# A hybrid attention layer on eight cores: the norm row loaded first, filler matmuls around its spreading, masks and part of the output issued by ScalarE

**Trace summary.** The page is one execution under the profiler, slowest core; times in us unless marked ns, Lnnn a source line. Parts: engine busy times, 40 slices in busy tenths (PEclk is TensorE's granted clock), DMA queues, the critical chain, the costliest instruction groups (busy, mean ns, idle before and its releaser), DMA issues.

```text
span 323.7 us, 4824 instructions; the slowest of 8 cores (318.8 to 323.7 us)
## 1 busy us (share of the span) xinstructions
PE 304.1 (94%) x1797; PEld 265.5 (82%) x1797; DVE 233.0 (72%) x441; ACT 208.2 (64%) x353; POOL 11.7 (4%) x28
## 2 busy tenths in 40 slices
PE   0889999999999999899999999999999999999992
PEld 0479988889988888788899998889999889778771
DVE  1578961669798967788688858658861457898994
ACT  3568865553664465857765667589672568896653
POOL 1020410000000001000000100000001000000000
PEclk9999899999999999999999999999998999998898
DMA  6667782132011320332413270503355006989901
GB/s 187 203 196 237 240 212 116 43 89 65 13 54 65 131 65 5 109 131 67 147 58 121 71 237 26 190 0 101 118 173 196 0 0 164 309 280 299 315 0 65
DMA packets 16232, 41.24 MB, mean 127 GB/s; under 512 B 1601, under 2 KB 7777, under 8 KB 16082
## 3 DMA queue, kind: packets, MB, share of 16 engines
q1 hardware_dynamic: 14976, 37.23, 36.3%
q0 software_dynamic: 1232, 3.72, 3.7%
q10 hardware_dynamic: 2, 0.00, 0.0%
HBM read 40.42 MB, written 0.52 MB: 127 GB/s over the span
## 4 chain that ended last, share of the span: by engine, by line
PE 81%; DVE 9%; ACT 4%; DMA 3%; issue 1%; POOL 0%; DVEq 0%; ACTq 0%; POOLq 0%
PE ps L558 20%; PE ps L560 19%; PE ps L559 19%; PE ps L768 6%; PE ps L737 6%; PE ps L725 3%; PE ps L724 3%; PE ps L578 2%; DVE wl L1013 2%; DMA table<-in_norm_g 2%; DMA table<-in_tab_wc 1%; PE ps L681 1%; PE ps L779 1%; DVE xl L1013 1%; DVE pt L1220 1%
## 5 line engine op out<-in xcount | busy, mean ns | idle before, releaser
L558 PE MATMUL ps<-wh,xh 128*128 128x256 f32 (+1 forms) x224 | 71.6, 319 | 2.0 <-DVE xl L1158 1.2
L559 PE MATMUL ps<-wl,xh 128*128 128x256 f32 (+1 forms) x224 | 69.9, 312 | 0.0
L560 PE MATMUL ps<-wh,xl 128*128 128x256 f32 (+1 forms) x224 | 69.8, 312 | 0.0
L1013 DVE TENSOR_TENSOR wl<-raw,wh 128x1024 fp32r<-128x1024 f32 x48 | 58.0, 1218 | 4.8 <-ACT wh L831 4.4
L831 ACT ACTIVATE wh<-raw 128x1024 fp32r<-128x1024 f32 x48 | 49.9, 1054 | 16.5 <-PE ps L560 14.0
L558 PE MATMUL ps<-xh,wh 128*128 128x512 f32 (+2 forms) x136 | 52.4, 385 | 0.0
L560 PE MATMUL ps<-xh,wl 128*128 128x512 f32 (+2 forms) x136 | 51.4, 378 | 0.0
L559 PE MATMUL ps<-xl,wh 128*128 128x512 f32 (+2 forms) x136 | 51.3, 377 | 0.0
L558 PEld LDWEIGHTS ps<-wh,xh 128*128 128x128 f32 x224 | 43.1, 192 | 5.5 <-DVE xl L1158 1.6
L560 PEld LDWEIGHTS ps<-wh,xl 128*128 128x128 f32 x224 | 43.1, 193 | 2.3
L559 PEld LDWEIGHTS ps<-wl,xh 128*128 128x128 f32 x224 | 43.2, 193 | 1.8
(11 more groups left out here) (209 smaller groups left out, 461.4 us busy)
## 6 DMA issues: line engine op xcount, KB each, us to landing
raw<-in_w_chunks SPq DMA_DIRECT2D x50, 512.0 KB, 4.4
xt<-in_x SPq DMA_DIRECT2D x8, 512.0 KB, 5.7
over_h<-in_w_chunks SPq DMA_DIRECT2D x6, 512.0 KB, 6.8
over_l<-in_w_chunks SPq DMA_DIRECT2D x6, 512.0 KB, 7.5
w<-in_w POOLq DMA_DIRECT2D x1, 1024.0 KB, 9.1
table<-in_tab_slc POOLq DMA_DIRECT2D x1, 512.0 KB, 3.8
table<-in_tab_dil POOLq DMA_DIRECT2D x1, 512.0 KB, 5.6
x_own<-in_x POOLq DMA_DIRECT2D x1, 512.0 KB, 3.9
```

What stands on the lines that cost most here:

```text
L558: nc.tensor.matmul(dst, lh, rh, start=first, stop=False, skip_group_check=True)
L559: nc.tensor.matmul(dst, lh, rl, start=False, stop=False, skip_group_check=True)
L560: return nc.tensor.matmul(dst, ll, rh, start=False, stop=last, skip_group_check=True)
L1013: nc.vector.tensor_tensor(low, given, high.bitcast(f32), ALU.subtract).then_inc(s_wl, 1)
```

**Starting point.**

- time, median of 3 runs: 323.86 us (323.57 to 324.53)
- the profiled execution's own time: 325.15 us
- its span on the slowest core (core 7): 323.7 us
- spans of all cores: 318.8 to 323.7 us
- granted TensorE clock, core 7: 0.978
- TensorE busy: 304.1 us, 94%
- VectorE busy: 233.0 us, 72%
- ScalarE busy: 208.2 us, 64%
- GpSimd busy: 11.7 us, 4%

**Reference program.**

```python
xn = rmsnorm(h, norm_g)                       # x * rsqrt(mean(x*x) + eps) * norm_g
proj = einsum('bsd,dc->bsc', xn, w_in)        # q, kv, gates, z of both branches, merge gates
o_nsa = nsa_attention(...) * silu(z_n)        # selected, window and compressed attention, 8 heads
o_dil = dilated_attention(...) * silu(z_d)    # three dilated patterns, 8 heads
merged = sigmoid(mg0) * (o_nsa @ w_br_nsa) + sigmoid(mg1) * (o_dil @ w_br_dil)
out = rmsnorm(h + merged @ w_out, final_g)
```

**Change tried.** The norm row is loaded by ScalarE's queue as its first instruction, into a row of the tile norm_gb. VectorE copies it in two halves into the zeroed table, and each of the two spreading matmuls waits for its own half. Thirteen matmuls of 128 columns (F) whose results nobody reads are put before, between and behind the first steps on TensorE. The first mask and the position rows behind it are issued by GpSimd once the row has been spread, and no longer after the seventh normed tile. The second and third mask are issued by ScalarE ahead of the exponentials of items 7 and 15, and no longer by GpSimd. ScalarE scales 384 instead of 512 columns of the output and issues their transfer itself. The order of the loads and of many steps is changed.

```diff
+OUT_ACT = 384
...
-NM0 GB Wl SQ0 Wh GC XT0 NM1 SQ1 Wl VN7:0 Wh XT1 VN7:1 SQ2 NM2 NM3 SQ3 VN3:0 E XT2 E VN3:1 SQ4 NM4 XT3 Wh E SQ5
...
+F F F NM0 F F F F GB Wl SQ0 F Wh F GC XT0 F F NM1 SQ1 F Wl F VN7:0 F Wh XT1 VN7:1 SQ2 NM2 NM3 SQ3 E VN3:0 XT2 E VN3:1 SQ4 NM4
+    XT3 Wh E Wl VN4:0 NM5 SQ5 Wl Wh GW VN4:1 XT4 SQ6 E VN5:0 VN5:1 SQ7 NM6 NM7 XT5 Wl Wh Q0:0 Wl Wh VN6:0 E VN6:1 XT6 XT7 Wl Wh
+    Wl Wh Q0:1 E Kslc.0:0 E Kslc.0:1 QE0 Kslc.1:0 E Wh QT0 Kslc.1:1 Wl VT:0 VT:1
+S0 E VTT N0 Ck.0:0 X0 Ck.1:0 VTE
...
-LOADS = "x0 w0 x1 w1 x2 x3 x4 w2 w3 x5 x6 x7 w4".split()
+LOADS = "x0 w0 x1 w1 x2 x3 w2 x4 x5 w3 x6 x7 w4".split()
...
-                for h in (1, 0):
-                    sp.wait_ge((s_fin_act, s_fin)[h], 1)
-                    sp.dma_start(out[:, h * HALF:(h + 1) * HALF], out_row[:, h * HALF:(h + 1) * HALF]).then_inc(s_out, 16)
+                sp.wait_ge(s_fin, 1)
+                sp.dma_start(out[:, OUT_ACT:D], out_row[:, OUT_ACT:D]).then_inc(s_out, 16)
...
-                pool.wait_ge(s_xn, NT - 1)
+                pool.wait_ge(s_spread, 2)
...
-                pool.wait_ge(s_max, STAT0[NH])
-                pool.dma_start(table[:, 0:WCOLS + CP], tab_wc_in).then_inc(s_tab, 16)
                 pool.wait_ge(s_s, FIRST_DIL)
                 pool.dma_start(qb[DH:AUG, :, :], slope_in[1]).then_inc(s_slope, 16)
-                pool.wait_ge(s_max, STAT0[FIRST_DIL])
-                pool.dma_start(table[:, :], tab_dil_in).then_inc(s_tab, 16)
...
-                    if step[0] == "GB":
-
-                        pe.wait_ge(s_g, 16)
+                    if step[0] == "F":
+                        nc.tensor.matmul(ps[:, 1, 0:P], mix_nsa[:, 0, 0:P], mix_nsa[:, 0, 0:P], start=True, stop=True)
+                    elif step[0] == "GB":
+
                         for b in range(2):
+                            pe.wait_ge(s_row, b + 1)
                             nc.tensor.matmul(ps[:, 4 + b, :], mix_nsa[:, 0, 0:P], table[:, b * HALF:(b + 1) * HALF],
                                              start=True, stop=True).then_inc(s_spread, 1)
...
-                            nc.scalar.activation(out_row[:, 0:HALF], out_row[:, 0:HALF], ACT.Copy, scale=fstat[:, 4:5]).then_inc(s_fin_act, 1)
+                            nc.scalar.activation(out_row[:, 0:OUT_ACT], out_row[:, 0:OUT_ACT], ACT.Copy, scale=fstat[:, 4:5]).then_inc(s_fin_act, 1)
+                            act.wait_ge(s_fin_act, 1)
+                            act.dma_start(out[:, 0:OUT_ACT], out_row[:, 0:OUT_ACT]).then_inc(s_out, 16)
...
-                act.wait_ge(s_zero, 1)
-                act.wait_ge(s_zero_dve, 1)
-                act.dma_start(table[0:1, :], norm_g.rearrange("(o d) -> o d", o=1)).then_inc(s_g, 16)
+                act.dma_start(norm_gb[0:1, :], norm_g.rearrange("(o d) -> o d", o=1)).then_inc(s_g, 16)
...
+                        if i == NH - 1:
+                            act.wait_ge(s_max, STAT0[NH])
+                            act.dma_start(table[:, 0:WCOLS + CP], tab_wc_in).then_inc(s_mask, 16)
+                        if i == FIRST_DIL - 1:
+                            act.wait_ge(s_max, STAT0[FIRST_DIL])
+                            act.dma_start(table[:, :], tab_dil_in).then_inc(s_mask, 16)
...
-                            nc.vector.tensor_scalar(out_row[:, HALF:D], out_row[:, HALF:D], fstat[:, 4:5], None, ALU.mult).then_inc(s_fin, 1)
+                            nc.vector.tensor_scalar(out_row[:, OUT_ACT:D], out_row[:, OUT_ACT:D], fstat[:, 4:5], None, ALU.mult).then_inc(s_fin, 1)
...
+                nc.vector.memset(eps[:, :], EPS).then_inc(s_warm, 1)
                 nc.vector.memset(table[:, HALF:T], 0.0).then_inc(s_zero_dve, 1)
-                nc.vector.memset(eps[:, :], EPS).then_inc(s_warm, 1)
+
+                dve.wait_ge(s_g, 16)
+                dve.wait_ge(s_zero, 1)
+                nc.vector.tensor_copy(table[0:1, 0:HALF], norm_gb[0:1, 0:HALF]).then_inc(s_row, 1)
+                dve.wait_ge(s_zero_dve, 1)
+                nc.vector.tensor_copy(table[0:1, HALF:T], norm_gb[0:1, HALF:T]).then_inc(s_row, 1)
...
-                            dve.wait_ge(s_tab, 16 * (i // NH + 1))
+                            dve.wait_ge(*((s_mask, 16 * (i // NH)) if i else (s_tab, 16)))
```

More of the change, by code:

```diff
@@ new lines @@
+S0 E VTT N0 Ck.0:0 X0 Ck.1:0 VTE
+S1 T0 L0 Wh N1 X1 Ck.1:1 E Wh Ck.0:1 E
+S2 PV0 Wh T1 Kwin.0:0 L1 N2 X2 Wl E Kwin.0:1
+S3 Wl T2 PV1 CHk:0 L2 CHk:1 N3 X3 Kwin.1:0 Kwin.1:1 E PV2 T3 L3
+S4 Wl E Cv.0:0 X4 Cv.0:1 PV3 N4 O1 T4
+S5 E Cv.1:0 Wh Cv.1:1 L4 N5 Wl
+S6 X5 Wh E Wl T5 X6 Wh Wh E L5 Wl N6 PV4 MG0:0 MG0:1 PV5 COk:0
+S7 T6 E COk:1 CHv:0 L6 X7 CHv:1 O3 N7 K1.0:0 O5 K1.0:1 E Wl E Wh T7
+S8 K1.1:0 PV6 Wh L7 X8 N8 K1.1:1 Wl E
+S9 L8 PV7 Wl T8 K0.0:0 COv:0 X9 E N9 O7
+S10 E Wh COv:1 K0.0:1 T9 X10 Wl Wh PV8 Wh L9 K0.1:0 N10 Wl Wh
@@ new lines @@
+S11 Q1:0 X11 Wl T10 N11 Wh PV9 Q1:1 L10 Wl K0.1:1 E O9
+S12 E T11 L11 V0.0:0 PV10 N12 Wl
+S13 X12 V0.0:1 Wl Wh T12 PV11 N13 X13 E V0.1:0 L12 V0.1:1 O11 T13
+S14 L13 PV12 X14 N14 E Z0:0 PV13 Wh Wl T14
+S15 L14 Wl Wh V0.2:0 X15 N15 Wl Z0:1 L15 Wh E T15 Wl PV14 V0.2:1 QT1 V0.3:0 Wh V0.3:1 QE1 E O13
+S16 Wl Z1:0 Wh Wh Wl PV15 Wl Wh E ZT0 X16 N16
+S17 Z1:1 T16 K2.0:0 E L16 K2.0:1 X17 O15 Wh N17 G0 PV16 ZT1 G1
+S18 E T17 X18 L17 N18 Wh Wl Wl Wh K2.1:0 K2.1:1 PV17
+S19 E T18 V1.0:0 V1.0:1 X19 Wh PV18 L18 N19 Wl E Wl T19 Wl Wh Wh
@@ new lines @@
+S20 MG1:0 V1.1:0 X20 Wl V1.1:1 E MG1:1 N20 V1.2:0 Wh E Wh T20 L19
+S21 Wl O17 PV19 V1.2:1 E Wl O19 X21 K3.0:0 E G2 L20 K3.0:1 K3.1:0 E Wh K3.1:1 V1.3:0 N21 Wl E Wh V1.3:1 Wh
+S22 T21 Wl PV20 BRnsa.0:0 X22 Wh L21 N22 E Wl BRnsa.0:1 PV21 O21 T22 Wh Wh X23
+S23 Wl Wl Wl Wh MG3:0 N23 MG2:0 Wh Wh Wh L22 Wl T23 Wh PV22 MG2:1 Wh Wh MG3:1 Wl Wl E PV23 BRdil.1:0 E Wl L23 Wl BRdil.0:0 Wl
+    Wl O23 Wh BRdil.0:1 G3 Wl BRdil.1:1 Wh Wh Wh BRnsa.1:0 MT0 TB Wl E BRnsa.1:1 Wl E Wh MT1 MT2 WO.1:0 ME0 E Wl ME1 Wl MT3 Wl
+    WO.0:0 WO.0:1 Wh Wh Wl WO.1:1 ME2 Wh Wl WO.0:2 ME3 Wl WO.0:3 Wl WO.1:2 WO.1:3 Wh Wh E E
@@ L269, in read_schedule @@
             steps.append((word, next(high if word == "Wh" else low)))
-        elif word in ("VTT", "VTE", "GW", "TB", "GB", "GC"):
+        elif word in ("VTT", "VTE", "GW", "TB", "GB", "GC", "F"):
             steps.append((word,))
@@ L278 @@
 SCHEDULE = read_schedule()
+assert SCHEDULE.index([step for step in SCHEDULE if step[0] == "U" and BANK[step[1]] == 1][0]) > max(
+    i for i, step in enumerate(SCHEDULE) if step[0] == "F")
 TURNS = [step for step in SCHEDULE if step[0] in ("QT", "T", "ZT")]
@@ L368, in program @@
         s_zero, s_zero_dve = sem("s_zero"), sem("s_zero_dve")
+        s_row, s_mask = sem("s_row"), sem("s_mask")
         s_g, s_ones, s_spread, s_table, s_const, s_ident, s_gpos, s_tab, s_aug, s_w1, s_w2 = (
```

**Forecast.** The prediction took TensorE to bound nearly the whole span; 2.5 us at the start, about 0.2 at the end and 0.2 from the second mask made 2.9 us, giving 321.0 us, range 319.0 to 323.2.

**After the run.** Faster: a run takes 0.75% less time than it did.

The kernel after took 321.69 us, median of its runs, against 324.19 us for the kernel before on the same chip. The ratio is 0.9925, with a 95% interval of 0.9899 to 0.9951, so it is 2.5 us faster (the interval is 1.6 to 3.3 us). In some executions, whatever the kernel, the four cores of one half of the chip run longer at a lower granted clock; ratios leave such executions out (here one of 357.26 us), and where every execution was one, as in four of the experiments, only the cores 0 to 3 are compared.

A forecast was written before the change was run, and what follows sets the result against it.

The forecast's parts named there:

- The landing of the row: Start: norm row, issued first about 0.9 us earlier, was to land after 4 to 5.7 us.
- the prediction's own bounds: Start: landing after 4 to 5.7 us plus about 0.5 us for a copy; spreading matmuls start at about 5.7 us.
- What the fillers do to the spreading: Start, TensorE: fillers bring the higher clock, so spreading takes 1.6 to 2.2 us instead of 3.77.
- Only a part is kept: Before TensorE closes up: later tiles, loads and casts take back some of 3.3 to 4.6 us; 2.5 us counted.
- The second mask: Stretch where the second mask is loaded: it may arrive sooner, but TensorE is busy there; 0.2 us.
- The end: After the last matmul: output transfers issued by two engines, with a shorter last ScalarE step, save about 0.2 us.
- The sum: Whole kernel: gains at the start, end and second mask total 2.9 us, giving 321.0 us.

**Why the prediction was right, and where a step of it was wrong.**

**The main cause.** The kernel got faster because the norm row is loaded as ScalarE's first instruction and no longer behind two clears of a table. With this one change made alone the kernel took 323.59 us against 326.02 us, a ratio of 0.9911 (0.9880 to 0.9942); the whole change has 0.9925 (0.9899 to 0.9951). On a second chip the slowest of the cores 0 to 3 fell from 321.8 to 319.6 us (medians of 11 and 8 executions) by the row alone. The rest of the change, taken together, adds nothing that these measurements show. The profile had it: at 7.23 us the token side was ready, and the first normed tile's second half started only at 11.35, behind a row that landed at 7.42 and a spreading of 3.77 us.

**The landing of the row was mis-sized.** The prediction let it land 4 to 5.7 us after its issue. It was there at 3.63 us, 2.8 us after its issue at 0.81 (2.2 to 3.0 us over the eight cores). In the kernel before the same 4 KB took 5.72 us, issued at 1.70 behind two transfers of 512 KB and beside a third. By the prediction's own bounds the matmuls would start at 5.3 to 7.0 us; it took 5.7 and gave no reason. The Trainium skill, page "DMA: Bandwidth & Descriptors", section "Anatomy of one DMA — SWDGE (gpsimd) path", gives a fixed cost of about 2.0 us for a transfer on GpSimd's queue; on ScalarE's queue, beside loads of 512 KB, the trace has 2.8 us here and 1.4 to 2.9 us with the row changed alone.

**What the fillers do to the spreading was mis-sized on the core that sets the time.** The prediction had the seven fillers ahead of it bring TensorE to its higher clock and the spreading shrink from 3.77 to 1.6 to 2.2 us. On core 7 it took 3.28 us. The direction was right: over the eight cores it took 1.88 (on two cores, as predicted) to 3.28 us, and 3.39 to 3.75 us in the same kernel without fillers. The first tile's transposes took 1.21 to 1.23 us on all eight cores, where they had taken 2.16 on core 7; with the row alone and no filler they took 1.22 to 1.25 us on four cores and 1.71 to 1.94 on four. On core 7 the fillers ran for 3.35 us and most of the spreading still ran at the lower of TensorE's two clocks, 1.2 GHz: the median of its four records is 1.06 us in both kernels, and the first matmuls near their later speed are those from 7.4 us on. The Trainium skill, page "TensorE: Matmul & The Clock Gate", section "What's actually happening", has the array at 1.2 GHz when idle until activity releases it. The trace agrees: the work after an idle start is slow in both kernels, and the same form of transpose takes 0.11 us later on (eight in 0.87). It was luck that the sum came out on core 7: an earlier start (4.26 us, not 5.7) and a longer spreading ended at 7.54 us, where the prediction had 7.7.

**A shorter spreading moved nothing behind it.** Taken out of the kernel after, the fillers left the second tile at 13.1 to 14.3 us, where it was 13.1 to 14.3 with them. Once the row is early, the first weight chunk holds the chain on seven of eight cores. On core 7 it lands at 8.36 us, its cut stands in ScalarE's order before the copy of the spread row, and the second tile waits for both. In time, without the fillers the slowest of the cores 0 to 3 took 320.1 us on the second chip, 1.7 us less than the kernel before there; in the whole change it took 319.2 to 320.3 us on the first chip. A gain of some tenths of a microsecond from the fillers is neither shown nor excluded.

**Only a part is kept, as the prediction said, and one of its reasons, the loads, is seen.** Of 3.2 us won at the first normed tile 2.8 are left at the second tile's transposes (14.25 us, from 17.06) and 2.5 in the time. The prediction did not work its 2.5 us out from rows, so that number is luck. In the kernel after, on core 7, TensorE is idle for 1.4 us between 30 and 50 us, where the kernel before had none. There the load of the last token tile takes 8.92 us, because the first mask, 512 KB, is issued at 21.39 and no longer at 36.92 us and is under way beside it; the mask itself takes 11.9 us instead of 3.8. With the mask issued late again, TensorE has no idle time between 30 and 40 us on any of 16 cores, where the kernel after had 0.37 to 1.08 us on five of eight. The 0.3 us between 40 and 50 us is not the mask's: up to 0.25 us of it is there with the mask late as well. In time the two chips do not agree. On the second the kernel after with the mask late took 318.1 us on the slowest of the cores 0 to 3, against 320.1 with the mask early and without fillers. On the third, where the granted clocks were lower, its ratio was 0.9942 (0.9917 to 0.9966), no better than the whole change or the row alone. So the loss is shown in the traces, and its worth in time stays open.

**The second mask was mis-read, and its term came out nearer to 0.6 than to 0.2 us on core 7.** The prediction put it at 0.2 us because TensorE is busy while it is loaded, which it read from 128 to 133 us. The idle time comes just behind: from 133 to 136 us TensorE was busy for 2.07 of 3 us in the kernel before and for 2.71 in the kernel after. Over the eight cores it was idle for 0.07 to 0.93 us between 128 and 160 us before, and for 0.27 to 0.30 us after, so the other cores gain less or lose. Another part is given back later: on the second chip TensorE was idle for 2.8 us between 260 and 310 us with the row alone and for 3.1 to 3.2 us in the kernel after without fillers. None of this was tried by itself in time.

**The end was right.** Two engines issue the output at 316.75 and 316.87 us, and the time from the last row sum to the end of the span falls from 6.0 to 5.8 us, the 0.2 us that were predicted.

**The clock does not explain the row's gain, and its part in the whole change's 2.5 us is open.** The profile of the kernel before has granted clocks of 0.976 to 0.995 and that of the kernel after 0.994 to 0.998, and their slowest spans differ by 3.8 us, more than the times. The fillers cannot be credited with this: on a third chip a kernel with all fillers had 0.977 to 0.985 in its profile. There the kernel before had 0.962 to 0.990 and the row alone 0.960 to 0.989, and the row alone gained 2.4 us. What the fillers do hold is the clock from 9 to 19 us: it is 1.00 on all 32 cores profiled with fillers and 0.66 to 0.83 on 18 of the 32 without. Why chips and executions differ later on stays open.

**The sum.** Predicted were 2.9 us less and 321.0 us; measured were 2.5 us less and 321.69 us.

**What to carry to other kernels.**

A small load that everything waits for should be the first thing in a queue, and should not wait for the clearing of its target: land it elsewhere and copy it, if one partition's copy takes 0.41 us and the clears cost 0.9 us of issue time. Filler matmuls for the clock are worth a test against the same kernel without them, and should be read on every core: here they shortened the next matmuls by 0.1 to 1.9 us, and nothing came of it, since a weight load held the chain. A stretch in which an engine looks full should be read together with the one behind it, where a late transfer shows. A transfer moved forward into a phase that is full of loads (here a mask of 512 KB) should be weighed by which later load it delays.

**What the runs showed of the hardware.**

- A 4 KB load landed 1.4 to 3.1 us after its issue at 0.81 us (48 cores in six profiles) and 5.72 us after one at 1.70 us, with two loads of 512 KB issued before it (core 7 of the kernel before). Which of the loads held it back was not tried.
- The four records of the spreading, 512 columns each, took 1.88 to 3.40 us in all on the 24 cores where seven fillers (3.35 us of TensorE) ran right ahead of them, and 3.34 to 3.75 us on the 24 cores where the row was early and nothing ran ahead. The same program gave all these values on different cores.
- Without fillers the granted clock fell below full between 9 and 19 us on 18 of 32 cores (0.66 to 0.83 over the stretch), with them on none of 32.
- Later on a granted clock of 0.81 came in stretches of 3.5 to 15.1 us, at the same times on neighbouring cores (0 and 1, 2 and 3, and so on), in kernels with and without fillers, and on the second chip in none of the cores 0 to 3. A mean of 0.98 in one profile and 0.997 in another says little about the kernels.
- A load of 512 KB, issued on GpSimd's queue among the token loads, took 7.1 to 11.9 us to land on 16 cores, and 3.4 to 4.6 us on 24 cores where it was issued behind them.
